# A two-layer diffusion trunk on 8 cores: the turn of the normalized tokens in the first sweep by DMA transpose

## The edit

The turns of groups 2 to 7 are taken off TensorE. SyncE transposes each xn tile of the next group by DMA into hT, at the second `v` step of the group before; VectorE applies scale and shift in place on hT, at the places of the old turn steps. Groups 0 and 1 stay as they are. Layer 1's modT is no longer 16 column chunks in one step: two chunks follow each ada block, into PSUM bank 7, and part2 starts at step 129 of the list rather than 122.

```diff
--- before.py
+++ after.py
@@ -340,12 +340,12 @@
         part1 += [("scd", 1), ("adal", (1, ADA1[0])), ("adal", (1, ADA1[1]))]
         part2 = []
         for i, cb in enumerate(ADA1):
-            part2 += [("ada", (1, cb))] + ([("adal", (1, ADA1[i + 2]))] if i < 10 else [])
+            part2 += [("ada", (1, cb))] + ([("modT", (1, cb - 1))] if 0 < cb < 8 else []) + ([("adal", (1, ADA1[i + 2]))] if i < 10 else [])
             if i == 3:
                 part2 += [("gx", (1, 0)), ("gx", (1, 1)), ("wlt", 0), ("wlt", 1)]
             if i >= 4:
                 part2 += [("wt", i - 4)] + ([("wlt", i - 2)] if i < 10 else [])
-        part3 = [("modT", (1, 0)), ("ar", (1, 0)), ("ar", (1, 1)), ("wcl", 0)]
+        part3 = [("modT", (1, 7)), ("ar", (1, 0)), ("ar", (1, 1)), ("wcl", 0)]
         part4 = [("dturn", 0), ("dturn", 1), ("dkv", 0), ("dkv", 1), ("dkT", 0), ("dkT", 1)]
         main = []
         for m in range(8):
@@ -360,7 +360,7 @@
                 main += [("mix", (m, h - 1))] if h else []
             main.append(("mix", (m, 3)))
         out, at = [("norm", t) for t in range(4)] + [("turn", (0, h)) for h in range(4)], 0
-        for part, lo, hi in ((gates, 25, 31), (part1, 40, 113), (part2, 122, 197), (part3, 197, 200), (part4, 232, 246)):
+        for part, lo, hi in ((gates, 25, 31), (part1, 40, 113), (part2, 129, 197), (part3, 197, 200), (part4, 232, 246)):
             out += main[at:lo]
             for i in range(lo, hi):
                 out.append(main[i])
@@ -498,7 +498,7 @@
 
 
     def pe(e):
-        ring = [0, 0, 0]
+        ring, modT_z = [0, 0, 0], []
 
         def take(key, banks=(0, 1, 2, 3, 4, 5), which=0):
             z, n = P.take(key, banks[ring[which] % len(banks)])
@@ -516,15 +516,19 @@
                 i = e.matmul(out=P.f[z][g:g + 32, 0:256], lhsT=scd_[l][:, k, :], rhs=st[:, k, :], start=k < 4, stop=k >= 4)
             i.then_inc(P.full[z], 1)
 
-        def modT_of(l, mod):
-            z, n = take(("modT", l))
-            e.wait_ge(*P.emptied(("ada", l, 7)))
-            e.wait_ge(*C.at("sell", 0))
-            e.wait_ge(P.free[z], n)
-            for ch in range(16):
-                i = e.matmul(out=P.f[z][:, 2 * ch:2 * ch + 2], lhsT=mod[:, ch * 128:(ch + 1) * 128], rhs=sel[:, 256:258],
-                             start=True, stop=True)
-            i.then_inc(P.full[z], 1)
+        def modT_of(l, mod, cbs, bank=None):
+            if 0 in cbs:
+                modT_z.append(take(("modT", l)) if bank is None else P.take(("modT", l), bank))
+                e.wait_ge(P.free[modT_z[-1][0]], modT_z[-1][1])
+                e.wait_ge(*C.at("sell", 0))
+            z, n = modT_z[-1]
+            for cb in cbs:
+                e.wait_ge(*P.emptied(("ada", l, cb)))
+                for ch in (2 * cb, 2 * cb + 1):
+                    i = e.matmul(out=P.f[z][:, 2 * ch:2 * ch + 2], lhsT=mod[:, ch * 128:(ch + 1) * 128], rhs=sel[:, 256:258],
+                                 start=True, stop=True)
+            if 7 in cbs:
+                i.then_inc(P.full[z], 1)
 
         def bcast(key, mod, second, c0):
             z, n = take(key)
@@ -566,7 +570,7 @@
         e.wait_ge(*C.at("ident", 0))
         for cb in range(8):
             ada(0, cb)
-        modT_of(0, mod0)
+        modT_of(0, mod0, range(8))
         z, n = take("swT")
         e.wait_ge(*C.at("consp", 3))
         e.wait_ge(P.free[z], n)
@@ -579,6 +583,8 @@
         for w, k in S1:
             if w == "turn":
                 m, kp = k
+                if m >= 2:
+                    continue
                 if kp == 0:
                     for j in range(4):
                         e.wait_ge(*C.at("xn", 4 * m + j))
@@ -587,7 +593,7 @@
                 m, j = k // 4, k % 4
                 if j == 0:
                     for kp in range(4):
-                        e.wait_ge(*P.emptied(("turn", m, kp)))
+                        e.wait_ge(*(C.at("hTm", (m, kp)) if m >= 2 else P.emptied(("turn", m, kp))))
                 if k == 0:
                     weights(3)
                 proj((w, k), hT[m % 2], win, 3, j * 128)
@@ -616,7 +622,7 @@
             elif w == "ada":
                 ada(*k)
             elif w == "modT":
-                modT_of(1, mod1)
+                modT_of(1, mod1, (k[1],), 7)
             elif w in ("gx", "gc", "ar"):
                 l, cb = k
                 c0 = (D if w == "ar" else 0 if l == 0 else 2 * D) + cb * 512
@@ -834,7 +840,7 @@
                 e.wait_ge(*C.at("xl", k))
                 if k >= 4:
                     e.wait_ge(*C.at("xn", k - 4))
-                    e.wait_ge(*P.filled(("turn", k // 4 - 1, 3)))
+                    e.wait_ge(*(C.at("xnT", k - 4) if k >= 12 else P.filled(("turn", k // 4 - 1, 3))))
                 e.activation(out=xn[k % 4][:], in_=xt[k % 4][:], func=AF.Square, accum_out=ss[k % 4][:, 0:1]).then_inc(*C.done("sq", k))
             elif w == "xb":
                 z, n = P.of((w, k))
@@ -1029,9 +1035,16 @@
                     norm(7)
             elif w == "turn":
                 m, kp = k
-                if m >= 2:
-                    e.wait_ge(*P.filled(("u", m - 2, 3)))
-                turned((w,) + k, 0, 0, hT[m % 2], (2 * kp, 2 * kp + 1), 512)
+                if m < 2:
+                    turned((w,) + k, 0, 0, hT[m], (2 * kp, 2 * kp + 1), 512)
+                    continue
+                if kp == 0:
+                    for j in range(4):
+                        e.wait_ge(*C.at("xnT", 4 * m + j))
+                for kk in (2 * kp, 2 * kp + 1):
+                    o = e.tensor_scalar(out=hT[m % 2][:, kk, :], in0=hT[m % 2][:, kk, :], scalar1=AB[0][:, 0, kk:kk + 1],
+                                        scalar2=AB[0][:, 0, 8 + kk:9 + kk], op0=ALU.mult, op1=ALU.add)
+                o.then_inc(*C.done("hTm", k))
             elif w == "v":
                 m, j = k // 4, k % 4
                 if j == 0 and 0 < m < 7:
@@ -1084,7 +1097,7 @@
             elif w == "scd":
                 e.wait_ge(*P.filled(("co", 1, 1)))
                 scd_of(1)
-            elif w == "modT":
+            elif (w, k) == ("modT", (1, 7)):
                 modT_of(1)
             elif w == "dturn":
                 if k == 0:
@@ -1421,7 +1434,8 @@
             if (w, k) == ("gb", (7, 3)):
                 for j in range(29, 32):
                     e.wait_ge(*C.at("stx", j))
-                e.wait_ge(*P.filled(("turn", 7, 3)))
+                for j in range(28, 32):
+                    e.wait_ge(*C.at("xnT", j))
                 e.wait_ge(*P.filled(("u", 6, 3)))
                 for jc in range(4):
                     for r2 in range(2):
@@ -1432,6 +1446,13 @@
                     e.wait_ge(*C.at("wl", 4))
                 e.wait_ge(*C.at("xn", k))
                 x_load(k + 4)
+            elif w == "v" and 4 <= k < 28 and k % 4 == 1:
+                m = k // 4 + 1
+                e.wait_ge(*P.filled(("u", m - 2, 3)))
+                for j in range(4):
+                    e.wait_ge(*C.at("xn", 4 * m + j))
+                    e.dma_start_transpose(out=hT[m % 2][:, :, j * 128:(j + 1) * 128], in_=xn[j][:]
+                                          ).then_inc(*C.landed("xnT", 4 * m + j, j))
             elif w == "mix":
                 i = 4 * k[0] + k[1]
                 e.wait_ge(*C.at("ym", (w, k)))
```

## What the kernel has to compute

```python
for layer in range(2):
    shift, scale, gate = split(silu(c) @ ada_w[layer] + ada_b[layer], 3)
    h = rms_norm(x, norm_g[layer]) * (1.0 + scale) + shift      # x: 4096 x 1024 per core
    # layer 0, mixer_ab: parallel head groups
    u, v, g_a, x_b, g_b = split(h @ w_in)                       # five blocks of 512 columns
    v = layer_norm(v)                                           # chunks of 128 tokens
    y_a = u * (einsum('bnphc,hqp->bnqhc', v, s_w) + s_b) * silu(g_a)
    y_b = real(fft2(x_b, axes=(tokens, channels))) * silu(g_b)
    x = x + gate * (concat(y_a, y_b) @ w_out)
    # layer 1: rotary, windowed attention with sinks and context keys, silu gate, w_out_c
return rms_norm(x, final_g)
```

## Baseline

| what | us |
|---|---|
| median of three runs (lowest 1223.23) | 1223.8 |
| the profiled execution's own time | 1222.25 |
| its span, slowest core | 1220.3 |
| TensorE busy | 1118.3 (92%) |
| VectorE busy | 791.7 (65%) |
| ScalarE busy | 551.6 (45%) |
| GpSimd busy | 405.5 (33%) |
| chain of waits, share of TensorE | 80% |

### One profiled run, no edit

How to read it: one execution, slowest core, us unless ns; L and a number is a source line. 1 busy time by engine, 2 the same in 40 slices (tenths; PEclk the granted TensorE clock), 3 DMA queues, 4 the chain that set the end, 5 groups by cost and what they waited for, 6 DMA issues and landing times.

```text
span 1220.3 us, 27822 instructions; the slowest of 8 cores (1211.9 to 1220.3 us)
## 1 busy us (share of the span) xinstructions
PE 1118.3 (92%) x8728; PEld 547.2 (45%) x8728; DVE 791.7 (65%) x1413; ACT 551.6 (45%) x764; POOL 405.5 (33%) x512
## 2 busy tenths in 40 slices
PE   2697999997999997789999999999999999999985
PEld 0443454543445546534444444444444444444442
DVE  0224446553454445557787888888888888888874
ACT  1013331312312126326646656566566656656673
POOL 0213145621445210024334333333333333333332
PEclk9998999998998997999999999999999999999998
DMA  8996624437582975633352544445263434525222
GB/s 261 212 211 194 212 62 147 126 131 265 158 277 64 177 188 202 229 95 53 98 133 66 132 98 113 101 103 128 68 141 88 126 89 109 122 69 123 52 73 70
DMA packets 172236, 163.68 MB, mean 134 GB/s; under 512 B 116672, under 2 KB 150976, under 8 KB 166336
## 3 DMA queue, kind: packets, MB, share of 16 engines
q1 hardware_dynamic: 160864, 141.95, 43.0%
q0 software_dynamic: 2016, 11.57, 5.9%
q10 hardware_dynamic: 9216, 8.39, 2.1%
HBM read 112.62 MB, written 33.55 MB: 120 GB/s over the span
## 4 chain that ended last, share of the span: by engine, by line
PE 80%; DMA 7%; issue 4%; DVE 3%; SPq 2%; POOL 2%; ACT 1%; ACTq 0%; DVEq 0%; POOLq 0%
PE p L770 23%; PE p L549 12%; PE p L819 9%; PE p L760 8%; PE p L541 7%; PE p L789 7%; PE p L809 6%; DMA xb_scratch<-s_xbo 2%; DMA s_awst<-ada_w 2%; PE p L516 1%; PE p L562 1%; PE p L525 1%; PE p L722 1%; DMA sgb_scratch<-s_sgo 1%; DMA s_yTg<-yT_scratch 1%
## 5 line engine op out<-in xcount | busy, mean ns | idle before, releaser
L950 ACT ACTIVATE s_PT<-p 128x1024 bf16<-128x1024 f32 x316 | 307.8, 1020 | 124.4 <-PE p L789 124.4
L770 PE MATMUL p<-s_winc,s_hTl 128*128 128x512 bf16 x1280 | 292.7, 380 | 0.2 <-DVE s_hTl L1187 0.2
L770 PEld LDWEIGHTS p<-s_winc,s_hTl 128*128 128x128 bf16 x1280 | 117.5, 98 | 166.7 <-issue 38.0
L549 PE MATMUL p<-s_hT,s_win 128*128 128x512 bf16 x768 | 177.1, 379 | 2.6 <-ACT s_sga L828 1.5
L1220 DVE TENSOR_TENSOR s_PT<-s_PT,s_maskb 128x1024 bf16<-128x1024 bf16 x124 | 124.6, 1005 | 30.5 <-ACT s_PT L950 30.2
L541 PE MATMUL p<-s_win,s_hT 128*128 128x512 bf16 x512 | 124.7, 395 | 7.5 <-DVE s_hT L992 4.7
L1370 POOL TENSOR_TENSOR s_qr<-s_ra,s_rb 128x512 bf16<-128x512 f32 x64 | 90.3, 1411 | 94.1 <-DVE s_rb L1206 94.0
L819 PE MATMUL p<-s_wo,s_ogT 128*128 128x512 bf16 x512 | 117.6, 383 | 3.8 <-DMA s_ogT<-s_og 3.6
L760 PE MATMUL p<-s_wout,s_yTg 128*128 128x512 bf16 x480 | 114.4, 384 | 5.5 <-DMA s_yTg<-yT_scratch 5.5
L1381 POOL TENSOR_TENSOR s_og<-s_on,s_sgl 128x512 bf16<-128x512 f32 x64 | 85.4, 1335 | 100.2 <-DVE s_on L1241 99.5
L549 PEld LDWEIGHTS p<-s_hT,s_win 128*128 128x128 bf16 x768 | 73.4, 98 | 90.2 <-issue 9.0
(11 more groups left out here) (156 smaller groups left out, 1545.9 us busy)
## 6 DMA issues: line engine op xcount, KB each, us to landing
s_xt<-x SPq DMA_DIRECT2D x32, 512.0 KB, 6.8
s_x1t<-x SPq DMA_DIRECT2D x32, 512.0 KB, 4.3
out<-s_x1t SPq DMA_DIRECT2D x32, 512.0 KB, 2.9
s_awst<-ada_w SPq DMA_DIRECT2D x12, 1024.0 KB, 12.5
s_awstl<-ada_w SPq DMA_DIRECT2D x12, 1024.0 KB, 8.2
s_yTg<-yT_scratch SPq DMA_DIRECT2D x15, 512.0 KB, 4.6
s_win<-w_in_ab POOLq DMA_DIRECT2D x5, 1024.0 KB, 16.2
s_winc<-w_in_c POOLq DMA_DIRECT2D x5, 1024.0 KB, 24.8
```

The lines of the kernel that those rows point to most:

```text
L549: i = e.matmul(out=P.f[z][:, 0:nt], lhsT=win[:, blk, k, c * 128:(c + 1) * 128], rhs=h[:, k, :], start=k == 0, stop=k == 7)
L770: i = e.matmul(out=P.f[z][:], lhsT=hT1[k % 2][:, kk, :], rhs=winc[:, blk, kk, :], start=kk == 0, stop=kk == 7)
L950: e.activation(out=PT[i % NP][:], in_=ap(P.f[z], 0, [[1, 1024]]), func=AF.Exp, scale=0.125).then_inc(P.free[z], 1)
```

## Expected

The prediction took TensorE to bound the sweep, 90% or more busy in every slice but one from the fifth to the fifteenth. Its terms, 12 + 5 + 2 - 2 = 17 us off, gave 1207 us, range 1197 to 1218.

## Measured

The kernel now needs 1.3% more time.

| | us |
|---|---|
| before, median | 1223.9 |
| after, median | 1242.0 |
| ratio, 95% interval | 1.0134 (1.0110 to 1.0158) |
| profiled execution after, and its span | 1239.39, 1236.7 |

The change makes the kernel 1.3% slower, 16.4 us by the ratio; 1207 us was forecast. In some executions of every kernel here one die or both run at a lower granted clock and the time is some per cent longer; the medians count these and the ratios leave them out, so where the two differ the ratio decides.

The account below looks back on a forecast made before the run.

Parts of the forecast that it names:

- 5 and 2 us off for the split and shifted modulation: Layer 1's modT and ada blocks: 5 us off at the pause near 370 us, 2 us at that before 287 us.
- 2 us given back to DMA traffic: In the sweep, DMA engines already up to 8 and 9 tenths busy with ada and weight loads: 2 us lost.
- they should land in time: Each group's four DMA transposes need about 8 us; TensorE has five projections of about 1.8 us before the first modulation.
- The rival I named: Sweep: 4.9 us of transposes per group in SyncE's queue delay ada loads; 38 us lost, 1250 us; slower by over 2%: 0.04.
- 12 us off for the transposes: Sweep, groups 2 to 7: 192 transposes leave TensorE, 10.8 us by the chain, 14.5 by busy time; 12 us taken.
- VectorE has room in the sweep: VectorE, 2 to 6 tenths busy in the sweep, has room; no cost in us was put on it.
- The low clock: After the pause near 370 us, eight projections at half speed, 3.38 us; this should mostly go, within the 5 us off.
- the small matmuls: The 32 tiny matmuls after 375.90 us, 6.96 us: turned two chunks at a time, they still cost their time.

## Afterwards

### Why the prediction was wrong

The forecast was 12 us off for 192 transposes leaving TensorE, 5 and 2 us off for the split and shifted modulation, 2 us given back to DMA traffic, and so 1207 us. The kernel took 1242.0 instead of 1223.9.

**The step that failed: "they should land in time".** This was said of the four DMA transposes of each group. The main cause of the slowdown is the last one of group 7. It is issued at 384.64 us, 0.9 us behind five 1 MB weight loads for layer 1 that GpSimd issues from 383.7 us on, and it lands 38.02 us later; VectorE idles for 25.38 us and TensorE for 19.0. TensorE's granted clock was 0.50 of full speed, the 1.2 GHz level, from 409.8 to 426.9 us, after the engine had stopped at 405.2, so that the first 16 projections behind the stall took 4.74 us where the 16 ahead took 3.62. With only those loads held back until the transposes had landed, the same kernel took 1222.5 us, ratio 0.9992 instead of 1.0134: 17.4 us. With group 7 alone turned on TensorE it took 1224.2 us. I had put the transposes' price at SyncE's queue (1.23 us each) and a landing of 3.4 us, taken from layer 1, where no transfer of GpSimd's queue runs. The page before listed the weight loads with a median landing of 24.8 us, and they were never held against the new transfers. The other five groups did land in time: VectorE's remaining waits for transposes come to 1.8 us.

Why a transfer of 256 KB waits for 5 MB is visible in the packets. The 24 transposes added 25,342 packets to the kernel's 172,236, about 1056 each, of some 250 bytes; the five loads together are 720 packets of about 7.3 KB. On each of 16 engines that is 66 small packets against 45 large ones. The trace shows the queues taking turns by the packet. From 388 to 420 us, on the core of the stall (queue, then packets, MB and share; the loads are on q0, the transpose on q1, ScalarE's stores on q10):

```profile
q0 software_dynamic: 678, 5.03, 92.7%
q10 hardware_dynamic: 576, 0.52, 4.8%
q1 hardware_dynamic: 676, 0.16, 4.0%
```

One small packet went for each large one, 676 against 678, and the transpose had to wait until the large ones were nearly through: it landed at 422.65 us, and the last load, issued at 386.2 and 36.0 us under way, at 422.2. The Trainium skill, "DMA: Bandwidth & Descriptors", section "Queues, rings and completion order", says that each engine goes round its queues packet by packet. The trace agrees, in the counts over all 16 engines.

**The rival I named was the wrong one.** I gave the slower side to SyncE's queue holding back the loads of layer 1's adaLN weights, with pauses in four groups, 38 us lost (four pauses of at most 9 us make 36). These loads landed in a median of 8.9 us instead of 8.2, and TensorE's waits for them went from 6.0 to 7.8 us (medians of eight cores). The risk was one transfer, held up by loads from another queue, and I gave it no chance.

**"12 us off for the transposes" didn't come either.** With the stall taken away by holding the five loads back the change is worth nothing (0.9992, 0.9968 to 1.0016), and with group 7 on TensorE and the loads where they were it is the same (1.0001, 0.9977 to 1.0025), though its modulation part alone, with every group turned on TensorE, gives 5.1 us (0.9958, 0.9937 to 0.9979). So the turns by DMA, forecast at 12 us won and 2 given back, come out as no gain even with nothing large in their way; whether as a small loss the intervals, which overlap slightly, leave open. The turn of one group, 32 transposes, was priced at 1.8 us, and the lengths of the groups say where it was won and where not. From the kernel with the modulation part alone to the one with the loads held back (medians of eight cores), group 1 goes from 60.6 to 63.7 us, group 2 from 52.9 to 51.3, group 3 from 46.2 to 48.4, group 4 from 54.9 to 54.2, group 5 stays at 44.7, group 6, where the held-back loads are, goes from 40.9 to 43.5. Only group 2 gives about what I priced.

In groups 1 and 3 TensorE waits for the context tokens' work on the other engines, and transposes that lay inside such waits are worth nothing when they go. Its waits on core 4 for the kernel with the loads held back, first in 104 to 180 us, then, of group 3, in 224 to 272 us:

```profile
PE p L545 <- DVE s_hTc L998: 4.1, 1, 4.1
PE p L516 <- DVE s_vh L1013: 2.6, 1, 2.6
...
PE p L545 <- DVE s_yTc L1138: 2.4, 1, 2.4
PE p L647 <- DVE s_usg L1074: 0.6, 1, 0.6
```

With every group turned on TensorE the first of these was 1.8 us, ahead of the transposes, and the last two were not there. Group 1 adds something that I hadn't priced, the in-place modulation of group 2 standing in VectorE's list between the two halves of s_hTc, the context tokens' hT. It lasts 2.75 us there, beside an operation of GpSimd (timelines of VectorE and of GpSimd):

```profile
153.24 1.36 DVE L998 TENSOR_SCALAR s_hTc<-p,s_AB 128x256 bf16<-128x256 bf16 x4
154.51 2.75 DVE L1045 TENSOR_SCALAR s_hT<-s_hT,s_AB 128x512 bf16<-128x512 bf16 x2
157.19 1.35 DVE L998 TENSOR_SCALAR s_hTc<-p,s_AB 128x256 bf16<-128x256 bf16 x4
...
154.69 2.43 POOL L1327 TENSOR_TENSOR s_wout<-s_stg,s_gx 128x1024 bf16<-128x1024 f32 x1
```

I had read the busy share of TensorE and applied it to all six groups. That group 2's turn by DMA costs the kernel time isn't settled: put back on TensorE, with the loads still held back, it let group 2 begin 2.4 us earlier, but the time was the same (0.9991 against 0.9992).

Three smaller differences lie beside this, and no run takes them apart. TensorE's waits for the adaLN loads are 8.8 us with the loads held back and 6.8 with the modulation part alone (medians of eight cores, 5.9 to 11.6 and 6.1 to 7.6). In group 6 the granted clock fell to half for 3.4 us on seven of the eight cores with the loads held back, and on none with the modulation part alone. And part of what the sweep wins is lost behind it: from its last projection to the first one of the output weights it is 58.3 us before, 60.2 with the loads held back and 60.7 with the modulation part alone (medians of eight cores, which differ among themselves by up to 7 us).

**"VectorE has room in the sweep": by its share, but the operation grew.** In the changed kernel the in-place modulation takes 721 ns in the mean, from PSUM it takes 535. That this costs the kernel time is not shown; VectorE's busy time rose from 791.7 to 799.0 us:

```profile
L1045 DVE TENSOR_SCALAR s_hT<-s_hT,s_AB 128x512 bf16<-128x512 bf16 x48 | 32.6, 721 | 27.2 <-DMA s_hT<-s_xn 27.2
...
L998 DVE TENSOR_SCALAR s_hT<-p,s_AB 128x512 bf16<-128x512 bf16 x8 | 3.8, 535 | 0.0
```

**Right: the modulation.** Split over the blocks of the adaLN projection, with their start moved, it gave 5.1 us of the 7 forecast, as a run of this part alone shows; the two steps of it were not run apart. The low clock went as forecast: in that run the eight projections behind the small matmuls take 1.75 us, where they took 3.38, and the granted clock, 0.50 before from 375.9 us on, is 1.00. The forecast left the small matmuls at their full cost, but they had run at that low clock too, and their mean fell from 352 to 241 ns.

### What to carry to other kernels

Before moving work to DMA, list every transfer of every queue that can be in flight with the new one, the bulk loads from GpSimd's queue first, and ask which wait stands behind it; a landing time read in another stage holds for the traffic of that stage alone. Start large prefetches after small transfers that an engine waits for, by an explicit wait: here one wait was worth 17 us. The order of issue can be built into the lists: here the loads stood right behind the `norm` whose tile the last transpose needed, and so they came first on every core. And price work taken off an engine group by group: it is worth its time only where the engine was bound, while work that filled a wait is worth nothing.

### What the runs showed of the hardware

A 128x1024 bf16 DMA transpose within SBUF lands in a median of 3.4 us in layer 1 (5.5 at most), of 6.4 us in the sweep, and in 38.0 us beside five 1 MB loads from another queue. It is 1056 packets of about 250 bytes, and beside those loads one of them went for each packet of 7.3 KB (676 against 678 in 32 us).

The in-place modulation of 128x512 bf16 in SBUF takes 396 ns at best, less than the 535 from PSUM, but up to 2435 ns. The long ones lie beside GpSimd's work: on the eight cores 114 of them take more than 600 ns, and each overlaps an operation of GpSimd. Changed kernel, timeline: the pair of modulations takes 1.68 us, where a pair takes 0.73 elsewhere, and ends 0.15 us behind GpSimd's operation, which had begun 0.23 us after it.

```profile
365.99 1.68 DVE L1045 TENSOR_SCALAR s_hT<-s_hT,s_AB 128x512 bf16<-128x512 bf16 x2
366.22 1.30 POOL L1312 TENSOR_TENSOR s_ya<-s_svt,s_usg 128x512 bf16<-128x512 f32 x1 [5.51 <-DVE s_svt L1085]
```

The Trainium skill, "SBUF — State Buffer", section "SBUF: two separate sides", says that VectorE's two-port modes and GpSimd exclude each other on a shared pair of ports, for the length of an instruction; these lines agree in that the second modulation, 0.40 us of work elsewhere, ends only when GpSimd's operation has ended. Which mode it ran in, the trace doesn't say.
